# First feed-forward product of a decoder step as three rounded passes per operand pair

### Which function is being tuned?

```python
def rmsnorm(x, g):
    return x * lax.rsqrt(jnp.mean(x * x, axis=-1, keepdims=True) + EPS) * g

def sq_relu_mlp(h, w1, w2):
    return jnp.square(jax.nn.relu(h @ w1)) @ w2          # w1 1024 x 4096, w2 4096 x 1024

    x = x + mixer(rmsnorm(x, norm_mix_g))
    x = x + cross_attend(rmsnorm(x, norm_x_g), mem_k, mem_v, w_q, w_o)
    x = x + sq_relu_mlp(rmsnorm(x, norm_ffn_g), w1, w2)
    return rmsnorm(x, norm_f_g)
```

### What was edited?

Each panel of the first product is rounded into a high part (ScalarE, up to 5 panels ahead, in the memory of `wide`), and the rest is left in its place as the low part (VectorE). The input is split in the same way (VectorE, in the memory of `branch`). A block is 8 x 3 products of 136 columns with rounded operands, accumulated into the same columns: high by high, high by low, low by high. The square of the hidden block moves from VectorE to GpSimd. The load of the final norm's gain, into the same memory as the high parts, is issued after the whole loop over weight pairs instead of within it, and waits for the last block of the first product.

```diff
@@ -66,6 +66,7 @@
 KEY_SLOTS = 3
 WARM_UP = 10
 FIRST = 6
+HI_SLOTS = 5
 Y_COLS = (0, 448, 1024)
 PANELS = [(n, c) for c in range(CT) for n in ("da", "db")]
 PANELS += [("a", g) for g in range(CT)]
@@ -184,7 +185,6 @@
     def sem(name):
         return ctx.enter_context(nc.semaphore(name))
-    ring = sb("ring", [P, RING, 2 * KT * P])
     x, h, squares = sb("x_in", [P, KT, TX]), sb("h", [P, KT, TX]), sb("squares", [P, KT + 1, TX])
     x1, x2 = sb("x1", [P, KT, T]), sb("x2", [P, KT, T])
     cols, mats = sb("cols_s", [P, N_COLS]), sb("mats_s", [P, N_MATS])
@@ -209,6 +209,9 @@
         place_end[0] += 4 * int(np.prod(shape[1:]))
         return nc.alloc_sbuf_tensor_at(name, shape, dt, offset=place[name])
+    ring_at = place_end[0] - 4 * RING * 2 * KT * P
+    ring = nc.alloc_sbuf_tensor_at("ring", [P, RING, 2 * KT * P], F32, offset=ring_at)
+    ring_lo = nc.alloc_sbuf_tensor_at("ring_lo", [P, RING, 2 * KT * P], F32R, offset=ring_at)
     mem_pair = placed("mem_pair", [P, 2, KT, N_MEM], F32R)
     mem_hi, mem_lo = mem_pair[:, 0], mem_pair[:, 1]
@@ -224,6 +227,12 @@
     extra_at = [place[name] for name in ("keys", "vals", "k_cache_s", "v_cache_s")]
     extra_at += [place["mem_pair"], place["mem_pair"] + 4 * KT * N_MEM]
     extra = [nc.alloc_sbuf_tensor_at(f"extra{i}", [P, 2 * KT * P], F32, offset=at) for i, at in enumerate(extra_at)]
+    extra_lo = [nc.alloc_sbuf_tensor_at(f"extra_lo{i}", [P, 2 * KT * P], F32R, offset=at) for i, at in enumerate(extra_at)]
+    up_hi = nc.alloc_sbuf_tensor_at("up_hi", [P, HI_SLOTS, KT * P], F32R, offset=place["wide"])
+    up_in = nc.alloc_sbuf_tensor_at("up_in", [P, KT, 2, T], F32R, offset=place["branch"])
     apart = (place["branch"] - place["wide"]) // 4
     w_second = nc.alloc_sbuf_tensor_at("w_second", [P, 2, apart], F32R, offset=place["wide"])
@@ -307,6 +316,7 @@
     ss_max, ss_exp, ss_ready = sem("ss_max"), sem("ss_exp"), sem("ss_ready")
     x2_sq, x2_sum, ms_ready, hid_scaled = sem("x2_sq"), sem("x2_sum"), sem("ms_ready"), sem("hid_scaled")
     hidden_ready = sem("hidden_ready")
+    up_hi_ready, up_lo_ready, up_in_hi = sem("up_hi_ready"), sem("up_lo_ready"), sem("up_in_hi")
     x3_turned, x3_sq, x3_bias, x3_std, y_rstd, y_left, y_ready = (sem(n) for n in (
         "x3_turned", "x3_sq", "x3_bias", "x3_std", "y_rstd", "y_left", "y_ready"))
     xs_sq, xs_sum, xs_std, ys_rstd, ys_ready = (sem(n) for n in ("xs_sq", "xs_sum", "xs_std", "ys_rstd", "ys_ready"))
@@ -336,6 +346,13 @@
         at = PANEL_OF[panel]
         return home(at // 2)[:, (at % 2) * KT * P:(at % 2 + 1) * KT * P]
+    def low(panel):
+        at = PANEL_OF[panel]
+        h = HOME_OF[at // 2]
+        whole = ring_lo[:, h, :] if h < RING else extra_lo[h - RING][:, :]
+        return whole[:, (at % 2) * KT * P:(at % 2 + 1) * KT * P]
     def has_come(panel):
         i = PANEL_OF[panel] // 2
@@ -436,8 +453,8 @@
                     for u in range(0, KT, 2):
                         sp.wait_ge(*is_out(("v", u)))
                     sp.dma_start(v_d, vals[0:OWN_MEM, 0, :]).then_inc(v_stored, 16)
-                    sp.wait_ge(*is_done(("o", KT - 1)))
-                    sp.dma_start(gain_f, gain_d).then_inc(gain_in, 16)
+            sp.wait_ge(*is_done(("f1", FT - 1)))
+            sp.dma_start(gain_f, gain_d).then_inc(gain_in, 16)
             sp.wait_ge(y_ready, 1)
             sp.dma_start(y_d[:, y_part(1)], y[:, y_part(1)]).then_inc(outs, 16)
             sp.wait_ge(outs, 16 * 5)
@@ -720,15 +737,24 @@
             for m in range(KT):
                 unit("xo", m, attended if m == 0 else lambda k: att[:, k, :], T)
-            def gained_x2(k):
-
-                pe.wait_ge(gained, KT + k + 1)
-                return x3[:, k, :]
-
-
+            def up_unit(n):
+                free(("f1", n))
+                pe.wait_ge(up_hi_ready, n + 1)
+                pe.wait_ge(up_lo_ready, n + 1)
+                out = bank(("f1", n))
+                hi, lo = (w.rearrange("p (k c) -> p k c", k=KT) for w in (up_hi[:, n % HI_SLOTS, :], low(("f1", n))))
+                for k in range(KT):
+                    if n == 0:
+                        pe.wait_ge(gained, KT + k + 1)
+                    mm(out[:, 0:T], hi[:, k, :], up_in[:, k, 0, :], start=k == 0, stop=False)
+                    mm(out[:, 0:T], hi[:, k, :], up_in[:, k, 1, :], start=False, stop=False)
+                    ins = mm(out[:, 0:T], lo[:, k, :], up_in[:, k, 0, :], start=False, stop=k == KT - 1)
+                ins.then_inc(unit_done, 1)
             for n in range(FT):
-                unit("f1", n, gained_x2 if n == 0 else lambda k: x3[:, k, :], T)
+                up_unit(n)
                 if n == 0:
                     mean_squares(AUX0, x2_part).then_inc(x2_sum, 1)
             def last_turn(m):
@@ -907,11 +933,21 @@
               ACT.Copy).then_inc(out_sem(("sv_t", 0)), 1)
             for m in range(KT):
                 out(("o", m), att[:, m, 0:TOK], TOK)
+            def up_high(n):
+                act.wait_ge(*has_come(("f1", n)))
+                act.wait_ge(*is_done(("f1", n - HI_SLOTS) if n >= HI_SLOTS else ("o", KT - 1)))
+                f(up_hi[:, n % HI_SLOTS, :], raw(("f1", n)), ACT.Copy).then_inc(up_hi_ready, 1)
+            for n in range(HI_SLOTS):
+                up_high(n)
             for m in range(KT):
                 square(("xo", m), x2, m, x2_sq)
             for n in range(FT):
                 out(("f1", n), hidden[:, n, :], T, ACT.Relu)
+                if n + HI_SLOTS < FT:
+                    up_high(n + HI_SLOTS)
             f(soft[:, 0, 0:1], eps[:, :], ACT.Sqrt)
             def token_squares(turned, j, cols):
@@ -1210,20 +1246,36 @@
             values_out(2)
             values_out(3)
+            def up_low(n):
+                dve.wait_ge(up_hi_ready, n + 1)
+                v.tensor_tensor(low(("f1", n)), raw(("f1", n)), up_hi[:, n % HI_SLOTS, :].bitcast(F32),
+                                ALU.subtract).then_inc(up_lo_ready, 1)
+            def up_input(m):
+                dve.wait_ge(*is_out(("xo", m)))
+                v.tensor_scalar(up_in[:, m, 0, :], x2[:, m, :], col("norm_ffn_g", m), None, ALU.mult).then_inc(up_in_hi, 1)
+                dve.wait_ge(up_in_hi, m + 1)
+                v.scalar_tensor_tensor(out=up_in[:, m, 1, :], in0=x2[:, m, :], scalar=col("norm_ffn_g", m),
+                                       in1=up_in[:, m, 0, :].bitcast(F32), op0=ALU.mult,
+                                       op1=ALU.subtract).then_inc(gained, 1)
             for m in range(KT):
+                if m < HI_SLOTS:
+                    up_low(m)
                 residual(("xo", m), x2, x1, m)
-
-                gain(x3, x2, m, "norm_ffn_g", ("xo", m))
+                up_input(m)
             dve.wait_ge(x2_sum, 1)
             link(v.tensor_scalar(inv_ms, AUX0[:, 0:T], 1.0 / D_MODEL, EPS, ALU.mult, ALU.add))
             v.reciprocal(inv_ms, inv_ms).then_inc(ms_ready, 1)
             dve.wait_ge(ms_ready, 1)
-            for n in range(FT):
-                tile = hidden[:, n, :]
-                dve.wait_ge(*is_out(("f1", n)))
-                v.tensor_tensor(tile, tile, tile, ALU.mult).then_inc(hidden_ready, 1)
+            for n in range(HI_SLOTS, FT):
+                up_low(n)
             def decode_gain(m):
                 dve.wait_ge(*is_out(("f2", m)))
@@ -1350,6 +1402,8 @@
             pool.wait_ge(ms_ready, 1)
             for n in range(FT):
+                pool.wait_ge(*is_out(("f1", n)))
+                g_.tensor_tensor(hidden[:, n, :], hidden[:, n, :], hidden[:, n, :], ALU.mult).then_inc(hidden_ready, 1)
                 pool.wait_ge(hidden_ready, n + 1)
                 g_.tensor_tensor(hidden[:, n, :], hidden[:, n, :], inv_ms, ALU.mult).then_inc(hid_scaled, 1)
             pool.wait_ge(ys_rstd, 1)
```

### What did one profiled run look like?

How to read it: one execution, slowest core, us unless ns; L and a number is a source line. 1 busy time by engine, 2 the same in 40 slices (tenths; PEclk the granted TensorE clock), 3 DMA queues, 4 the chain that set the end, 5 groups by cost and what they waited for, 6 DMA issues and landing times.

```text
span 393.1 us, 8701 instructions; the slowest of 8 cores (391.3 to 393.1 us)
## 1 busy us (share of the span) xinstructions
PE 384.3 (98%) x3107; PEld 375.6 (96%) x3107; DVE 152.2 (39%) x368; ACT 90.1 (23%) x211; POOL 62.9 (16%) x131
## 2 busy tenths in 40 slices
PE   6999999999999999999999999999999999999994
PEld 6999999999999988999999978999999999999994
DVE  2262988619926476333433256133111110100102
ACT  2021013333344482021011451311111112000002
POOL 0004784012000000133420000022222221000000
PEclk9899999999999999999999999999999999999998
DMA  7999999999999399798996999089999999960001
GB/s 204 328 332 331 326 324 329 333 333 331 324 347 319 106 300 334 248 281 283 267 336 217 292 281 324 4 258 282 321 332 341 343 324 312 332 223 2 0 2 57
DMA packets 28888, 103.81 MB, mean 264 GB/s; under 512 B 3472, under 2 KB 3984, under 8 KB 28464
## 3 DMA queue, kind: packets, MB, share of 16 engines
q1 hardware_dynamic: 28416, 103.00, 81.1%
q10 hardware_dynamic: 432, 0.27, 0.2%
HBM read 102.23 MB, written 1.03 MB: 263 GB/s over the span
## 4 chain that ended last, share of the span: by engine, by line
PE 97%; DMA 1%; issue 0%; ACT 0%; DVE 0%; SPq 0%; POOLq 0%; DVEq 0%; ACTq 0%
PE ps L467 53%; PE ps L749 15%; PE ps L622 8%; PE ps L598 4%; PE ps L496 4%; PE ps L582 4%; PE ps L599 2%; PE ps L583 2%; DMA ring<-first 1%; PE ps L634 1%; PE ps L710 1%; PE ps L660 1%; PE ps L472 1%; PE ps L737 0%; PE ps L694 0%
## 5 line engine op out<-in xcount | busy, mean ns | idle before, releaser
L467 PE MATMUL ps<-h,ring 128*128 128x136 f32 (+2 forms) x640 | 76.8, 280 | 0.0
L467 PEld LDWEIGHTS ps<-h,ring 128*128 128x128 f32 x640 | 75.8, 189 | 0.2
L467 PE MATMUL ps<-h,extra 128*128 128x136 f32 (+1 forms) x384 | 45.6, 278 | 0.0
L467 PEld LDWEIGHTS ps<-h,extra 128*128 128x128 f32 x384 | 45.1, 189 | 0.0
L1038 DVE SCALAR_TENSOR_TENSOR conv<-d_ext,cols_s,conv 128x166 f32<-128x166 f32 x120 | 42.9, 430 | 0.0
L749 PE MATMUL ps<-big,ring 128*128 128x136 f32 x320 | 37.7, 279 | 0.0
L749 PEld LDWEIGHTS ps<-big,ring 128*128 128x128 f32 x320 | 37.4, 190 | 0.0
L467 PE MATMUL ps<-x_in,extra 128*128 128x136 f32 x256 | 30.1, 278 | 0.0
L467 PE MATMUL ps<-x_in,ring 128*128 128x136 f32 x256 | 30.0, 278 | 0.0
L467 PEld LDWEIGHTS ps<-x_in,extra 128*128 128x128 f32 x256 | 29.9, 189 | 0.0
L622 PE MATMUL ps<-branch,ring 128*128 128x136 f32 x256 | 29.8, 279 | 0.0
(11 more groups left out here) (205 smaller groups left out, 447.2 us busy)
## 6 DMA issues: line engine op xcount, KB each, us to landing
ring<-weights SPq DMA_DIRECT2D x126, 512.0 KB, 12.4
extra<-weights SPq DMA_DIRECT2D x52, 512.0 KB, 16.0
ring<-first SPq DMA_DIRECT2D x5, 512.0 KB, 9.6
big<-mem SPq DMA_DIRECT2D x1, 1024.0 KB, 19.9
k_cache_s<-k_cache SPq DMA_DIRECT2D x1, 1024.0 KB, 9.9
v_cache_s<-v_cache SPq DMA_DIRECT2D x1, 1024.0 KB, 12.3
x_in<-x SPq DMA_DIRECT2D x2, 332.0 KB, 5.8
mats_s<-mats SPq DMA_DIRECT2D x1, 608.0 KB, 20.0
```

Source lines behind the costliest of these rows:

```text
L467: ins = mm(bank((n, i))[:, 0:width], w[:, k, :], rhs(k), start=k == 0, stop=k == KT - 1)
```

### What were the times without the change?

| | before |
|---|---|
| time, median of 3 runs | 395.09 us (393.83 to 395.83) |
| span of the profiled execution, slowest core | 393.1 us (cores 391.3 to 393.1) |
| TensorE busy | 384.3 us, 98% |
| VectorE, ScalarE, GpSimd busy | 152.2, 90.1, 62.9 us |
| DMA | 103.81 MB, mean 264 GB/s |

### Faster or slower?

The kernel now needs 10.5% more time.

| | before | after |
|---|---|---|
| time | 395.5 us | 436.5 us |
| ratio | | 1.105 [1.100, 1.109] |
| span of the profiled execution | 393.1 us | 435.1 us (cores 430.4 to 435.1) |
| TensorE busy | 384.3 us | 414.5 us |
| VectorE, ScalarE, GpSimd busy | 152.2, 90.1, 62.9 us | 184.0, 120.6, 78.6 us |

The account below looks back on a forecast made before the run. The prediction took TensorE to bound the kernel from the output projection to the end. Its terms summed as 395.1 + 27.5 + 0.5 + 10 = 433 us; it predicted 432 us, range 409 to 442.

Parts of the forecast that it names:

- A narrow rounded pass is bound by its load: First product on TensorE: each narrow pass lasts as long as its load of 128 weight columns, 0.109 to 0.118 us.
- The first product gets 27.5 us longer, plus 0.5 us at its start: First product: 24 x 32 passes of 0.113 us take 86.8 us, 27.5 more; the other engines' work adds about 0.5 at the start.
- The rounding work of the other engines fits: First product: new work of ScalarE, VectorE and GpSimd stays under 2.7 us a block.
- The late gain stalls TensorE by about 10 us after the second unit: Second product: final gain lands behind the last weight pair, VectorE's first residual waits, TensorE stalls about 10 us.
- The way to the other side: First product: loads hide, passes cost 0.058 us, 14.8 us less; kernel 391 us; faster by over 0.5% given 0.11.

### Why was the prediction right, and where its terms were off?

The main cause of the measured 41 us is the number of weight loads on TensorE, 26 us of them. An fp32 product took two records, each with a weight load of its own and 0.116 us; the change replaced these 16 records a block by 24 rounded passes, each again with its load, and each cost 0.112 us, the time in which 128 weight columns are loaded, whether the pass streamed 68, 116 or 136 columns at the full clock. The first product grew from 59.5 to 86.2 us. The second cause, 15 us, is the load of the final gain, which moved behind the last weight panels: with it moved forward again, and the rounded passes kept, the kernel took 421.7 us instead of 436.5.

**A narrow rounded pass is bound by its load, 0.109 to 0.118 us.** Right, and shown. The prediction expected the load of 128 weight columns, and not the 136 streamed columns, to set the pace, and read that from two loads in the kernel before that start 0.11 us apart with only 8 columns streamed between them; for the 0.118 at the upper end it had no row. With the passes cut to 116 columns the kernel took 421.4 us, as with 136 (421.7, both with the gain loaded early); with half the weight columns in 20 of 24 passes, and the same number of passes, it took 392.6 us; with the high part of the weights loaded once for both halves of the input, the same columns streamed, 397.0 us. With 68 columns passes stayed 0.11 us apart while the clock was full. The Trainium skill, "TensorE: Matmul & The Clock Gate", section "LDWEIGHTS (loading the stationary operand)", says that a load's time goes with its weight columns, about columns / 1.2 ns, an estimate of 107 ns for 128 by its formula. The trace agrees within 5%: 111 to 112 ns. The Trainium skill, "TensorE: Matmul & The Clock Gate", section "Back-to-back issue gap", gives some 81 ns for each matmul of 128 columns, with its load, in a sustained stream; rounded fp32 operands here took 112 ns, and the measurement decides.

**The first product gets 27.5 us longer, plus 0.5 us at its start.** It was 26.6 us in the traces, both terms together. At 0.1117 us a pass, slightly under the 0.113 taken, 768 passes are 85.8 us of the 86.2, which leaves nothing to speak of for the start: TensorE worked through the rounding of the first panels, which ran beside the attention output.

**The rounding work of the other engines fits.** Right: in 10 us of the first product VectorE was busy 4.90 us, ScalarE 4.21 and GpSimd 3.06.

**The late gain stalls TensorE by about 10 us after the second unit.** The mechanism was right: VectorE waits for the gain before it adds the first residual of the second product, and TensorE for that residual. The kernel before with only this move took 410.5 us, 15 us more, with the same gap. The size was the step that missed. Its own inputs, panels landing until 9.4 us after the unit and 1.5 us for the gain, give 10.9; the slowest core of the changed kernel took 12.0 us from the end of the unit to the landing (368.04 to 380.04). The eight cores of that execution lie between 10.0 and 13.0 us, those of the kernel with this move alone between 10.9 and 13.6, and what spreads them stays open. The residual, its hand-over and the transpose come on top, so TensorE's next product starts 13.0 us after the unit. And a term was missing: after the gap the granted clock was at its half level (0.50), and the unit behind it took 10.12 us instead of 7.42, 2.7 us more. With the gain loaded early both vanish, 436.5 to 421.7.

**The way to the other side: loads hide behind the narrow passes, each at half an fp32 record, 0.058 us.** It did not come about: in runs of narrow passes those with full loads were 0.112 us apart. Even passes with 64 weight columns were 0.065 us apart.

Predicted 432 (the terms add up to 433), measured 436.5. By the traces the first product came out 1.4 us under its terms (26.6 for 28.0) and the stall with its clock nearly 6 us over (15.7 for 10). That the total is off by only 4.5 us is in part luck, as the two misses have opposite signs.

### What carries over to other kernels?

Count weight loads before columns: a pass whose columns stream in less time than its load takes gains nothing from a cheaper number format. Here the load of 128 weight columns took 0.112 us, and 136 columns at one a cycle of 2.4 GHz would take 57 ns, an estimate; the closest passes of 136 columns that were measured lay 65 ns apart. An fp32 product of 136 columns costs 0.232 us in two records and three rounded passes cost 0.335. Two loads for 272 and 136 columns came out level with fp32 (ratio 1.006, in a kernel that leaves the adding of the wide pass's second half out), so by these numbers splitting pays only where each load feeds more columns than that.

A small transfer that a late consumer needs belongs ahead of the transfers that wait for that stage's own buffers, and its memory should be chosen for that. Look at the wait as well: VectorE's wait for the gain stands ahead of its first residual, though the gain is first used after the sixth. By the code, a wait placed there would let the late load land behind running products; no run tried it.

### What did the runs show of the hardware beyond that?

TensorE's clock can fall while its rows show it fully busy. With 68 columns a pass in the first product and a load before each, the granted clock was 0.50 for the rest of that product (270 to 428 us, passes 0.21 us apart), though PE and PEld were busy 10.00 us of 10. With 116 or 136 columns and the same loads it stayed at 1.00. So fewer columns made the kernel 77 us slower (498.6 against 421.4).

GpSimd slows where its operations start during a subtraction of VectorE, which like them reads two tensors in SBUF. The scaling of a hidden block took 534 ns on average in the kernel with the gain loaded early and 1,235 ns in the one that also halves the weight columns of most passes, in the same stretch, 275 to 315 us. There the blocks, and with them the subtractions, follow one another faster, 1.75 us apart instead of 2.68.

Single operations point to which of the two starts first. With the gain loaded early the scaling starts before the subtraction and takes 0.48 us:

```profile
285.18 0.48 POOL L1410 TENSOR_TENSOR big<-big,mrstd 128x136 f32<-128x136 f32 x1
285.53 1.23 DVE L1254 TENSOR_TENSOR ring_lo<-ring,up_hi 128x1024 fp32r<-128x1024 f32 x1 [1.46 <-ACT up_hi L942]
```

With the high part loaded once for both halves of the input it starts during one, takes 1.38 us and ends (288.47) 0.34 us after the subtraction (288.13):

```profile
286.91 1.22 DVE L1254 TENSOR_TENSOR ring_lo<-ring,up_hi 128x1024 fp32r<-128x1024 f32 x1 [0.67 <-ACT up_hi L942]
287.09 1.38 POOL L1410 TENSOR_TENSOR big<-big,mrstd 128x136 f32<-128x136 f32 x1
```

The Trainium skill, "SBUF — State Buffer", section "🔬 SBUF: two separate sides", says that a VectorE operation with two SBUF inputs and a GpSimd operation that reads SBUF take turns at one port pair, and that the one that starts first keeps it to its end. The trace agrees, 0.48 against 1.38 us by which started first; no run here changes this alone. It cost no time yet, but at a block pace of 1.75 us GpSimd was busy 9.3 us of 10 (280 to 300 us), the nearest of the three engines to becoming a limit.
